# Router logits with the router's columns stationary, in four column tiles of TensorE

**Profiler page.** One profiled execution on the slowest core, in us unless ns is written; L12 is line 12 of the kernel. 1 busy time (PEld: TensorE's weight loads), 2 busy tenths in 40 slices (PEclk: granted clock), 3 DMA queues, 4 the chain that ended last, 5 costly groups with the idle time before them and its releaser, 6 DMA issues. The chain is left out here.

```text
span 770.7 us, 13329 instructions
## 1 busy us (share of the span) xinstructions
PE 696.7 (90%) x3942; PEld 596.9 (77%) x3943; DVE 449.5 (58%) x652; ACT 316.2 (41%) x547; POOL 159.0 (21%) x190
## 2 busy tenths in 40 slices
PE   3899999989999999999999989799999999999930
PEld 2899987679889889878888758677788877877820
DVE  4531146477376575666342667677876687786315
ACT  5422224443253244325221140365765566665214
POOL 2130000002002002120000001134443343433314
PEclk9999999999999999999999986999999999999975
DMA  9631031001001011137723202569998899996348
GB/s 265 142 67 55 28 105 41 28 0 29 28 28 42 14 54 46 65 134 270 243 113 117 111 30 86 189 188 277 319 303 236 247 291 273 294 281 185 56 120 347
DMA packets 62090, 110.76 MB, mean 144 GB/s; under 512 B 21330, under 2 KB 37986, under 8 KB 62036
## 3 DMA queue, kind: packets, MB, share of 16 engines
q1 hardware_dynamic: 54420, 93.32, 35.8%
q0 software_dynamic: 7632, 16.93, 10.3%
HBM read 95.15 MB, written 27.00 MB: 159 GB/s over the span
## 5 line engine op out<-in xcount | busy, mean ns | idle before, releaser
L1021 PE MATMUL banks<-b_xTh,b_wl 128*128 128x344 f32 x432 | 143.6, 332 | 5.3 <-DVE b_xTl L1437 4.9
L1021 PE MATMUL banks<-b_xTl,b_wh 128*128 128x344 f32 x432 | 140.4, 325 | 0.0
L1021 PE MATMUL banks<-b_xTh,b_wh 128*128 128x344 f32 x432 | 140.4, 325 | 0.0
L1021 PE MATMUL banks<-b_eh,b_xgl 128*128 (+1 forms) x208 | 83.8, 403 | 7.3 <-DVE b_el L1730 5.2
L1021 PE MATMUL banks<-b_w_block,b_mix_h 128*128 128x512 f32 (+1 forms) x288 | 90.1, 394 | 0.0
L1021 PEld LDWEIGHTS banks<-b_xTh,b_wl 128*128 128x128 f32 x432 | 83.4, 193 | 8.1 <-issue 7.5
L1021 PEld LDWEIGHTS banks<-b_xTl,b_wh 128*128 128x128 f32 x432 | 83.4, 193 | 0.0
L1021 PEld LDWEIGHTS banks<-b_xTh,b_wh 128*128 128x128 f32 x432 | 83.3, 193 | 0.0
L1021 PE MATMUL banks<-b_eh,b_xgh 128*128 (+1 forms) x208 | 81.3, 391 | 0.0
L1021 PE MATMUL banks<-b_el,b_xgh 128*128 (+1 forms) x208 | 81.1, 390 | 0.0
L665 POOL DMA_INDIRECT sum_rows<-b_mixedT,b_sum_i x25 | 50.1, 2005 | 131.6 <-DVE b_mixedT L1934 109.8
(11 more groups left out here) (302 smaller groups left out, 1272.3 us busy)
## 6 DMA issues: line engine op xcount, KB each, us to landing
b_w_raw<-in_w_gate_dram SPq DMA_DIRECT2D x32, 512.0 KB
b_w_raw<-in_w_up_dram SPq DMA_DIRECT2D x16, 512.0 KB
b_junk<-in_w_up_dram SPq DMA_DIRECT2D x16, 512.0 KB, 6.1
b_gf<-in_w_down_dram SPq DMA_DIRECT2D x16, 512.0 KB, 5.6
b_mixedT<-in_w_down_dram SPq DMA_DIRECT2D x16, 512.0 KB, 6.9
b_w_raw<-in_w_in_dram SPq DMA_DIRECT2D x14, 512.0 KB
b_x<-in_x_prompt_dram SPq DMA_DIRECT2D x8, 512.0 KB, 3.7
sum_rows<-b_x SPq DMA_DIRECT2D x8, 512.0 KB, 2.6
```

The source lines that it names most:

```text
L1021: mm = pe.matmul(out, lhs[:, c, 0:n], rhs(c), start=c == 0 and x == 0, stop=c == chunks - 1 and x == 2)
```

**Starting point.**

| what | value |
|---|---|
| time, median of 3 | 770.96 us |
| profiled execution, time and span | 772.73 us, 770.7 us |
| TensorE products (PE) busy | 696.7 us, 90% |
| TensorE weight loads (PEld) busy | 596.9 us, 77% |
| VectorE (DVE) busy | 449.5 us, 58% |
| ScalarE (ACT) busy | 316.2 us, 41% |
| DMA | 110.76 MB, mean 144 GB/s |

**Computes.**

```python
x = x + mixed @ w_out
xn2 = rmsnorm(x, norm2_g).reshape(n * t, D_MODEL)        # D_MODEL = 1024
# in hierarchical_moe(xt = xn2, ...):
coarse = (xt @ w_group + b_group).astype(jnp.float32)    # 4 columns
g_sel = jnp.argmax(coarse, axis=-1)
fine = (xt @ w_fine + b_fine).astype(jnp.float32)        # 16 columns
# ... the two best experts of the chosen group, their gates, the experts' products
```

**Modification.** The operands of the logits' products change places: the 20 columns of w_r are stationary, x2T's tokens move, and chunk c writes its 20x128 result to partitions 32*(c mod 4) and up, so that four column tiles of the array take two chunks each. ScalarE copies the four partial sums to `parts`; one product with `parts` stationary and `same_row` (ones where a row belongs to a column) moving adds them and puts tokens back on the partitions. That product is placed behind the next tile's first half projection. VectorE makes `same_row` and clears the bank once.

```diff
+            def parts_out(t):
+                n = rows_of(t)
+                act.wait_ge(parts_done, t + 1)
...
+                act.copy(parts[:, 0:n], bank[:, 7, 0:n]).then_inc(parts_ready, 1)
+
             def norm2(t, k):
                 n = rows_of(t)
+                if not isinstance(t, int) or t >= 1:
+                    parts_out(t - 1)
                 act.wait_ge(x2_ready, t + 1)
...
             def route(t):
...
                 if late(t):
+                    pe.wait_ge(parts_ready, t)
                     pe.wait_ge(logits_ready, t)
                 for c in range(KC):
-                    mm = pe.matmul(bank[0:n, 7, 0:NR], x2T[:, c, 0:n], w_r[:, c, :], start=c == 0, stop=c == KC - 1)
-                mm.then_inc(routed, 1)
+                    g = c % COL_TILES * COL_TILE
+                    mm = pe.matmul(bank[g:g + NR, 7, 0:n], w_r[:, c, :], x2T[:, c, 0:n], start=c < COL_TILES, stop=c >= KC - COL_TILES)
+                mm.then_inc(parts_done, 1)
+
+            def add_parts(t):
+                n = rows_of(t)
+                pe.wait_ge(parts_ready, t + 1)
+                pe.matmul(bank[0:n, 7, P:P + NR], parts[:, 0:n], same_row[:, :], start=True, stop=True).then_inc(routed, 1)
...
                 project_out(t + 1, 1 - k, range(1), part)
+                if late(t):
+                    add_parts(t - 1)
                 turn_x2(t, k)
                 project_out(t + 1, 1 - k, range(1, 2), part)
                 route(t)
...
             route(TILES - 1)
-            project_out(TILES, 0, range(1, 2), range(KC // 2, KC))
+            project_out(TILES, 0, range(1, 2), range(KC // 2, KC - 2))
+            add_parts(TILES - 1)
+            project_out(TILES, 0, range(1, 2), range(KC - 2, KC))
             turn_x2(TILES, 0)
             route(TILES)
+            add_parts(TILES)
...
+            st.along(dve.memset(bank[:, 7, 0:P], 0.0))
+            st.then(dve.tensor_copy(same_row[:, :], ident[:, 0:NR]))
+            for g in range(1, COL_TILES):
+                st.then(dve.tensor_tensor(same_row[:, :], same_row[:, :], ident[:, g * COL_TILE:g * COL_TILE + NR], ALU.add))
...
-                dve.scalar_tensor_tensor(out=lt, in0=bank[0:n, 7, 0:NR], scalar=rstd[1][0:n, col(t)], in1=b_r[0:n, :],
+                dve.scalar_tensor_tensor(out=lt, in0=bank[0:n, 7, P:P + NR], scalar=rstd[1][0:n, col(t)], in1=b_r[0:n, :],
```

More of the change, by code:

```diff
@@ L65 @@
 CHUNKS = QKV + 3 * CC
+COL_TILE = 32
+COL_TILES = P // COL_TILE
 BLOCK = 3
@@ L276, in hybrid_layer_step @@
         sum_i = [alloc(projecting, f"sum_i{i}", [P, 1], I32) for i in range(2)]
+        parts = alloc(projecting, "parts", [P, P])
+        same_row = alloc(projecting, "same_row", [P, NR])
         projecting.close()
@@ L344, in hybrid_layer_step @@
         x2_turned, x2T_ready, routed, logits_ready = sem("x2_turned"), sem("x2T_ready"), sem("routed"), sem("logits_ready")
+        parts_done, parts_ready = sem("parts_done"), sem("parts_ready")
         r_shifted, r_exp_ready, picks_ready, places_done = sem("r_shifted"), sem("r_exp_ready"), sem("picks_ready"), sem("places_done")
@@ L884, in stage @@
                 mix_hi(t, k)
+            def parts_out(t):
+                n = rows_of(t)
+                act.wait_ge(parts_done, t + 1)
+                if not isinstance(t, int) or t >= 1:
+                    act.wait_ge(routed, t)
+                    act.sem_inc(act_held, 1)
+                act.copy(parts[:, 0:n], bank[:, 7, 0:n]).then_inc(parts_ready, 1)
             def norm2(t, k):
                 n = rows_of(t)
+                if not isinstance(t, int) or t >= 1:
+                    parts_out(t - 1)
                 act.wait_ge(x2_ready, t + 1)
@@ L914, in _ @@
                 norm2(t, t % 2)
+            parts_out(TILES)
             act.wait_ge(out_done, ALLT)
@@ L1318, in _ @@
             project_out(TILES, 0, range(1))
+            add_parts(TILES - 2)
             turn_x2(TILES - 1, 1)
```

**Effect.** Run time went down by 0.89%.

The changed kernel takes 765.75 us, the median of 6 runs (762.79 to 766.84); the kernel before, run beside it and pooled with its first runs, takes 772.99 us (768.07 to 773.33). The ratio is 0.9911, 95% interval 0.9882 to 0.9940: 0.9% or some 6.9 us off. The profiled execution has a span of 763.5 us, against 770.7.

A forecast was written before the change was run, and what follows sets the result against it. TensorE was taken to bound the stage: per tile 1.70 - 0.9 - 0.25 = 0.55 us, 4.4 us for eight, about 4.3 us off in sum; 766.5 us predicted, range 762.5 to 771.5.

The forecast's parts named there:

- The stage and the carry-over: 349 to 436 us: TensorE busy for all 87.00 us, so cuts shorten the stage; expert stage (64.14 of 70) passes them on.
- Without overlap, no gain: Logits products of a full tile: swapped operands without overlap among column tiles stay at 1.70 us, some 106 ns each.
- The 133 ns: Per logits product if column tiles don't overlap and loads can't hide: 2.1 us, 0.65 more per tile with the sum, 776 us.
- Overlap of two at a time: Logits products: a chunk's second pass must follow its first in the same column tile, so about two overlap, 0.9 us.
- a floor set by the issue rate: Lower limit for a tile's sixteen logits products, taken from the eight-token route, whose 16 products took 0.70 us.
- The costs: Added per tile: the summing product's two 128-column loads, 0.21 us, and some switching; 0.25 us in the sum.
- The last logits: End of the stage: an added copy and product in series, about 0.7 us, mostly hidden by slack before VectorE at 457.07.

**Why the prediction was right, and where a step of it missed.**

**The main cause.** The gain is the simultaneous work of four column tiles. With every chunk in one column tile, all else as in the change, the route of a full token tile (the sixteen passes of its logits) took 1.86 us and the kernel 773.11 us, no faster than the kernel before, run beside it (771.64); with two it took 0.98 us, with four 0.56, where the old products had taken 1.70. The swap of operands and the load of 20 columns instead of 128 gain nothing alone: a product of 128 moving columns starts 0.11 us behind the one before it in the same column tile, and the old ones, with 20 moving columns behind a load of 128, were as far apart (1.70 us for sixteen). Those were held by their loads: in the sample tile, with the same 20 moving columns and only 8 to load, sixteen took 0.70 us from first start to last end, where a full tile's took 1.86. The Trainium skill, "TensorEngine Tiling (Array Packing)", section "When to Use Tiling", names this swap with four column tiles for a moving operand of 32 columns (here 20); the trace agrees, with 1.70 us to 0.56.

**The stage and the carry-over held.** TensorE was said to bound the stage and to hand the gain on. From the first tile's transposes to the last tile's the stage went from 102.76 us to 96.03, 6.73 off. What follows took 316.7 us before and 317.1 after, and the spans differ by 7.2; runs at a mean granted clock of 0.958 to 0.961 differ by 6.9 (773.06 and 766.17).

**Without overlap, no gain: held.** The prediction said that the swap alone leaves the route at 1.70 us. That was read off the samples' scores, products of the same 128 moving columns with a narrow load. With every chunk in one column tile the route takes 1.86 us, and a token tile 0.47 us more than before (14.09 against 13.62). The prediction feared 0.65 if narrow loads could not hide behind running products; they do hide, as the products of one column tile start 0.11 us apart while each next load, 0.10 us long, runs beside them. The 133 ns that it took for that case were a product and a small one behind it, not a product with an open load.

**Overlap of two at a time: wrong.** The prediction held that a chunk's second pass must follow its first in the same column tile and so blocks the others, and put the route at 0.9 us. The passes of one column tile do follow each other, but the others don't wait: products started in fours within some 0.02 us, a new four each 0.11 us. Even with four passes in a row for one column tile the route took 0.58 us. Nor was the old sample tile's 0.70 us for sixteen products a floor set by the issue rate, as the prediction had it: by the same measure a full tile's sixteen now take 0.63, the sample tile's 0.32. The route was thus sized 0.34 us too high, and the saving per tile 0.55 instead of the measured 0.86 us.

The trace of the kernel before had a hint. Each product of its attention scores uses 64 of the array's 128 rows, and a float32 product is two passes there too. Its timeline in four short stretches:

```profile
107.26 0.38 PE L1086 MATMUL banks<-b_kb,b_qs 64*128 64x256 f32 x2
107.26 0.60 PE L1086 MATMUL banks<-b_kb,b_qs 64*128 64x256 f32 x4
107.47 0.38 PE L1086 MATMUL banks<-b_kb,b_qs 64*128 64x256 f32 x2
107.69 0.38 PE L1086 MATMUL banks<-b_kb,b_qs 64*128 64x256 f32 x2
```

Two passes run side by side from 107.26, two more from 107.47 and from 107.69: pair after pair, though both passes of each head are written one behind the other. They share the array by rows and not by columns, so this did not yet prove that column tiles do the same. The same starts show that passes in one part of the array are not held apart by adding to one sum: each head's next pass comes 0.21 to 0.22 us later for 256 columns, whether it adds to the same sum or begins another, and that is twice the 0.11 us of 128 columns.

**The costs: right in sum.** The summing product and the switching between column tiles and the full array were put at 0.25 us a tile. The product takes 0.14, the transposes behind it lose 0.04, and the route starts 0.09 later than a projection product would (0.55 us after the pair ahead of it, 0.46 before): 0.27 us. Then 1.70 - 0.56 - 0.27 = 0.87 us, as measured.

**The last logits: held.** The prediction expected the slack there to hide most of the added copy and product. VectorE takes the logits up straight behind its previous row (449.40, then 449.47), as it did before, so the added copy and product cost nothing there. But the last full tile saved less than the others: from its transposes to those of the sample tile went 9.60 us after (436.79 to 446.39) and 10.11 before (443.89 to 454.00), 0.51 off instead of 0.86. There TensorE stood still before the sample tile's transposes until VectorE had made that tile's sum, 1.41 us before and 1.83 after, so its saving did not count in full:

```profile
446.39 0.66 PE L1287 MATMUL banks<-b_ident,b_x 8*128 8x8 f32 x8 [1.83 <-DVE b_x L1732]
```

**The size of the total.** 766.5 us was forecast and 765.75 measured. That closeness is luck in part: the sum gave 4.3 us off 770.96 and about 6.9 came (0.9% of 773), while the kernel before itself came out 2 us higher when it was run again, and the two misses nearly cancel.

**What to carry to other kernels.**

When TensorE bounds a stage and a product has few moving columns behind a full load, exchange the operands and spread the sum's chunks over the column tiles; the order of the chunks matters little (0.56 us in rotation, 0.58 with neighbours together), but the number of column tiles does (1.86, 0.98, 0.56 us). Count the entry and the exit: the first narrow load began only 0.55 us behind the start of the projection pair ahead of it (0.46 in the kernel before), and the next full load 0.22 us behind the first start of the last four products (354.40, then 354.62). Before an overlap is sized from a rule of order, look for products in the same trace that already share the array, and see whether their starts come in pairs.

**What the runs showed of the hardware.**

The sixteen passes come in four rounds 0.11 us apart, 0.44 us in all; the other 0.12 of the 0.56 us pass before the next projection starts, whose load begins only at 354.62, after 0.21 us in which no load ran. Between full-array products and column tiles the engine so lost about 0.09 us going in and 0.12 coming out.

A column tile seems to work off its own products while the issue runs ahead to the others: that fits one, two and four column tiles and both orders. The records don't show a product's column tile, and whether the engine or something ahead of it does the sorting was not tried.

The Trainium skill, "TensorE: Matmul & The Clock Gate", section "Measured speedup vs the span model", gives 2.38 times for three column tiles, with 512 moving columns, and a span of one product plus about 4 ns for each further tile. Here the route, with its way out, is 1.9 times as fast with two and 3.3 times with four as with one (1.86 over 0.98 and 0.56); four products span 0.31 us where one takes 0.29, so each further one adds about 7 ns here and not 4.

Executions of programs that are the same outside the stage differed by 3 us ahead of it and by 6.5 behind it, as much as the whole gain. The granted clock went with it: ahead of the stage 347.1 and 347.3 us at 1.00, 349.5 to 351.2 at 0.99; behind it 313.8 and 315.1 us at 0.93, 316.7 to 320.3 at 0.92. A stage's own length, cut between two marks in the trace, repeated to 0.2 us (96.03 and 96.18) for the two kernels with four column tiles.
